# Attention with keys on partitions, the maximum as an added contraction row, and values beside ones

### Which function is being tuned?

```python
SEQ, CTX_LEN, MLA_HEADS, QK_NOPE, QK_ROPE, V_DIM = 1024, 256, 8, 64, 32, 64
ATTN_SCALE = (QK_NOPE + QK_ROPE) ** -0.5
...
        s_nope = jnp.einsum('bqhd,bkhd->bhqk', qn_b, kn_all)
        s_rope = jnp.concatenate([
            jnp.einsum('bqhr,bkr->bhqk', qr0_b, kr_ctx),
            jnp.einsum('bqhr,bkr->bhqk', qrr_b, kr_lat)],
            axis=-1)
        p = jax.nn.softmax((s_nope + s_rope).astype(jnp.float32) * ATTN_SCALE, axis=-1)
        return jnp.einsum('bhqk,bkhd->bqhd', p.astype(v_all.dtype), v_all)
```

### What does the change do?

The unit of attention becomes a pass: one head and 512 queries, sixteen passes of ten steps, each step one tile of 128 keys. Scores come out with keys on partitions, 128 x 512, in the same three products of parts. Ahead of each pass, a first product of the high parts alone, with queries on partitions, gives the row maxima (five pieces a pass, woven into the pass before). The maxima are transposed and written, negated, into a 97th row of the queries' tile; the keys' tile has ones there, so that the product subtracts the maximum. The exponentials are used as they stand as the moving operand of one plain single-precision product a step, whose weights are 64 value columns beside 64 columns of ones: the output holds values (transposed) in 64 partitions and the sums in the other 64. VectorE takes the reciprocal of the sums and multiplies, straight into the tile that the output projection reads. The transposes of the probabilities, their copies, and the transposes of the outputs are gone. ScalarE writes the high parts of queries and keys in VectorE's place. GpSimd sets the constant rows, after the pooling, and rotates the first head's queries after that. Some tiles and the order of the expert slots move in memory, and the loads of the output projection's weights are spread over the attention.

```diff
...
-UNITS = HEADS * LT
+PASSES = 2 * HEADS
+STEPS = PASSES * NT
+LAG = 2
+RING = 3
 TAP_FIRST = 2
-TAP_STEP = 45
+TAP_END = 126
+MAX_AT = {0: -1, 1: 0, 3: 1, 5: 2, 7: 3}
+SHIFT_AT = NT - 1
+VALUES_AT = NT + 4
+PREP_AT = {"q": (0, 1, 2, 3), "kn": (1, 3, 5), "qraw": (6, NT + 2), "qrot": (8, NT + 5)}
...
+        O_LO = OB + 6656
+        O_QK = O_LO + 4 * NT * P
+        QT_lo = [part(O_QK + 3328 * n, 2 * SEQ, 2) for n in range(2)]
+        KT_lo = [part(O_QK + 3328 * n + 2 * SEQ, KEYS) for n in range(2)]
+        V = cut(OE, NT * HEADS * VD, NT)
+        V_one = [cut(O_LO + NT * P * n, NT * P, NT) for n in range(2)]
...
+                if kind == "shift":
+                    g = name[1]
+                    pe.wait_ge(max_ready, g + 1)
+                    for u in range(4):
+                        mm = nc.tensor.transpose(o[:, u * P:(u + 1) * P], top[:, g % 2, u:u + 1].to_broadcast([P, P]), ident)
...
-            def scores(i):
-                h, qt = i // LT, i % LT
-                if i == LT:
+            def row_pass(g, u):
+                h, half = g // 2, g % 2
+                p, n = h % 2, (NT // 2) * g + u + 1
+                if h == 1:
                     pe.wait_ge(odd_rope, 2)
-                if qt == 0:
-                    for name, _ in prep_slots(h):
-                        if name[0] != "q":
-                            slot_cleared(pe, name)
-                if i >= 2:
-                    pe.wait_ge(probs_ready, i - 1)
-                qs = slice(qt * P, (qt + 1) * P)
-                lat = 0 if i % 2 == 0 else 3
+                for named, _ in prep_slots(h):
+                    if named[0] == "kn" or (named[0] != "q" and named[-1] == half):
+                        kept_high(pe, named)
+                if n >= 1:
+                    pe.wait_ge(row_max, n)
+                at = 4 * half * P
+                if u < 0:
+                    for t in range(4):
+                        mm = nc.tensor.matmul(bank(t // 2, CTX, CTX * (t % 2)), QT_hi[p][0:HD, 1, at + t * P:at + (t + 1) * P],
+                                              KT_hi[p][0:HD, 0:CTX], start=True, stop=True)
+                else:
+                    for n in range(2):
+                        mm = nc.tensor.matmul(bank(n), QT_hi[p][0:HD, 0, at + u * P:at + (u + 1) * P],
+                                              KT_hi[p][0:HD, CTX + 512 * n:CTX + 512 * (n + 1)], start=True, stop=True)
+                mm.then_inc(row_scores, 1)
+            def scores(s):
+                g, t = s // NT, s % NT
+                h, half = g // 2, g % 2
                 p = h % 2
-                def product(o, rotated, keys):
-                    q_hi, q_lo = QT_hi[p][0:HD, rotated, qs], QT_lo[p][0:HD, rotated, qs]
-                    k_hi, k_lo = KT_hi[p][0:HD, keys], KT_lo[p][0:HD, keys]
-                    nc.tensor.matmul(o, q_hi, k_hi, start=True, stop=False)
-                    nc.tensor.matmul(o, q_hi, k_lo, start=False, stop=False)
-                    return nc.tensor.matmul(o, q_lo, k_hi, start=False, stop=True)
-                for n in range(2):
-                    product(bank(lat + n), 1, slice(CTX + 512 * n, CTX + 512 * (n + 1)))
-                if i >= 1:
-                    pe.wait_ge(probs_ready, i)
-                product(bank(2, 256, 256 * (i % 2)), 0, slice(0, CTX)).then_inc(scores_ready, 1)
-            def values(i, first, last):
-                h = i // LT
-                if first == 0:
-                    for part in range(3):
-                        slot_cleared(pe, ("P", i, part))
-                    if i >= 1:
-                        pe.wait_ge(O_kept, i)
-                for t in range(first, last):
-                    key = (t + CT) % NT if i % 2 == 0 else t
-                    mm = nc.tensor.matmul(bank(7, VD), probsT[:, i % 2, t, :], V[:, key, h * VD:(h + 1) * VD],
-                                          start=t == 0, stop=t == NT - 1)
-                if last == NT:
-                    mm.then_inc(O_ready, 1)
...
+                if t == 0:
+                    slot_cleared(pe, ("shift", g))
+                    for named, _ in prep_slots(h):
+                        if named[0] == "kn" or (named[0] != "q" and named[-1] == half):
+                            slot_cleared(pe, named)
+                    if g == 0:
+                        pe.wait_ge(presets, 1)
+                if s >= 2:
+                    pe.wait_ge(probs_ready, s - 1)
+                o = bank(BANK_S[s % 2])
+                keys, cols = slice(t * P, (t + 1) * P), slice(512 * half, 512 * (half + 1))
+                raw = int(t < CT)
+                q_hi, q_lo = QT_hi[p][0:HD + 1, raw, cols], QT_lo[p][0:HD + 1, raw, cols]
+                k_hi, k_lo = KT_hi[p][0:HD + 1, keys], KT_lo[p][0:HD + 1, keys]
+                nc.tensor.matmul(o, k_hi, q_hi, start=True, stop=False)
+                nc.tensor.matmul(o, k_lo, q_hi, start=False, stop=False)
+                nc.tensor.matmul(o, k_hi, q_lo, start=False, stop=True).then_inc(scores_ready, 1)
+            def values(s):
+                g, t = s // NT, s % NT
+                h = g // 2
+                o = bank(BANK_O[g % 2])
+                if t == 0 and g >= 2:
+                    pe.wait_ge(O_kept, g - 1)
+                pe.wait_ge(probs_ready, s + 1)
+                if t == 0 and g % 2 == 0:
+                    pe.wait_ge(value_kept, h + 1)
+                nc.tensor.matmul(o, V_one[h % 2][:, t, :], prob[s % RING], start=t == 0, stop=t == NT - 1).then_inc(values_done, 1)
+            for u in range(-1, 4):
+                row_pass(0, u)
+            slot(("shift", 0), "a")
+            for s, named in enumerate(slots_at):
+                g, t = s // NT, s % NT
+                for name, b in named:
+                    if name[0] == "shift":
+                        slot(name, b)
+                if s < STEPS:
+                    scores(s)
+                if t in MAX_AT and g + 1 < PASSES:
+                    row_pass(g + 1, MAX_AT[t])
+                for name, b in named:
+                    if name[0] != "shift":
+                        slot(name, b)
+                if LAG <= s < STEPS + LAG:
+                    values(s - LAG)
...
+                if kind in SPLIT:
+                    high_half(name, o).then_inc(split_high, 1)
+                    return
+                if kind == "shift":
+                    p, half = (name[1] // 2) % 2, name[1] % 2
+                    ins = nc.scalar.activation(QT_hi[p][HD:HD + 1, :, 512 * half:512 * (half + 1)],
+                                               o[HD:HD + 1, :].unsqueeze(1).to_broadcast([1, 2, 512]), ACT.Copy, scale=-1.0)
...
-            def exp(i):
-                act.wait_ge(nmax_ready, i + 1)
-                if i >= 2:
-                    b, n = slot_no[("P", i - 2, 2)]
-                    act.wait_ge(filled[b], n)
-                    b, n = slot_no[("P", i - 2, 1)]
-                    act.wait_ge(filled[b], n)
-                if i >= 4:
-                    act.wait_ge(O_kept, i - 3)
-                at = KEYS * (i % 2)
-                nc.scalar.activation(probs[:, i % 2, :], psum[:, at:at + KEYS], ACT.Exp, bias=nmax[:, 2 + i % 2:3 + i % 2],
-                                     scale=SCALE, accum_out=rsum[:, i % 4:i % 4 + 1]).then_inc(probs_ready, 1)
...
+            def exp(s):
+                act.wait_ge(scores_ready, s + 1)
+                if s >= RING:
+                    act.wait_ge(values_done, s - RING + 1)
+                nc.scalar.activation(prob[s % RING], bank(BANK_S[s % 2]), ACT.Exp, scale=SCALE).then_inc(probs_ready, 1)
+            def value_half(h):
+                if h >= 2:
+                    act.wait_ge(values_done, 2 * NT * (h - 1))
+                nc.scalar.copy(V_one[h % 2][:, :, 0:VD], V[:, :, VD * h:VD * (h + 1)]).then_inc(value_kept, 1)
...
+                if kind in ("qraw", "qrot"):
                     _, h, m = name
-                    rot, cols = int(kind == "qrot"), slice(512 * m, 512 * (m + 1))
-                    ins = two_parts(QT_hi[h % 2][0:HD, rot, cols], QT_lo[h % 2][0:HD, rot, cols], o[0:HD, :])
+                    kept_high(dve, name)
+                    raw, cols = int(kind == "qraw"), slice(512 * m, 512 * (m + 1))
+                    ins = nc.vector.tensor_tensor(QT_lo[h % 2][0:HD, raw, cols], o[0:HD, :],
+                                                  QT_hi[h % 2][0:HD, raw, cols].bitcast(F32), ALU.subtract)
                 elif kind == "kn":
                     _, h, m = name
+                    kept_high(dve, name)
                     w = min(512, KEYS - 512 * m)
                     cols = slice(512 * m, 512 * m + w)
-                    ins = two_parts(KT_hi[h % 2][0:NOPE, cols], KT_lo[h % 2][0:NOPE, cols], o[0:NOPE, 0:w])
-                elif kind == "O":
-                    _, p, m = name
-                    if p == 0:
-                        dve.wait_ge(pdif_ready, 2)
```

(230 more changed lines are left out.)

50 lines of the change are left out of this document (11 added, 39 removed).

### What does the profiler show before the change?

How to read it: one execution, slowest core, us unless ns; L and a number is a source line. 1 busy time by engine, 2 the same in 40 slices (tenths; PEclk the granted TensorE clock), 3 DMA queues, 4 the chain that set the end, 5 groups by cost and what they waited for, 6 DMA issues and landing times.

```text
span 1550.8 us, 24970 instructions
## 1 busy us (share of the span) xinstructions
PE 1423.3 (92%) x8773; PEld 1121.5 (72%) x8774; DVE 892.1 (58%) x1783; ACT 420.8 (27%) x844; POOL 364.3 (23%) x515
## 2 busy tenths in 40 slices
PE   4999998999999989999999899999999999999950
PEld 1654457878988878744434588899988989999950
DVE  5238648888788776344518655545454545454446
ACT  0221033334333335211210133313232232232212
POOL 1001036010000100034320033333332333333337
PEclk9999998999999999999999999999999999999985
DMA  9715410000000001340151799959699798885453
GB/s 320 285 55 169 157 45 1 1 1 1 1 1 1 1 1 48 118 181 28 41 203 55 258 295 337 339 112 303 168 345 287 221 291 241 259 251 108 95 138 160
DMA packets 132191, 229.64 MB, mean 148 GB/s; under 512 B 6269, under 2 KB 99830, under 8 KB 132086
## 3 DMA queue, kind: packets, MB, share of 16 engines
q1 hardware_dynamic: 116262, 170.67, 31.7%
q0 software_dynamic: 15872, 58.20, 15.9%
HBM read 187.96 MB, written 42.47 MB: 149 GB/s over the span
## 4 chain that ended last, share of the span: by engine, by line
PE 59%; DMA 21%; DVE 10%; issue 3%; POOL 2%; DVEq 1%; ACT 1%; SPq 1%; POOLq 0%; ACTq 0%
DMA acc_rows<-arena,id_out 19%; PE psum L633 9%; PE psum L1285 6%; PE psum L524 6%; PE psum L1134 5%; PE psum L644 4%; PE psum L548 4%; PE psum L1177 3%; PE psum L1122 3%; PE psum L1265 2%; PE psum L1267 2%; PE psum L1266 2%; DVE nmax L1642 2%; DVE arena L1523 2%; DVE arena L905 2%
## 5 line engine op out<-in xcount | busy, mean ns | idle before, releaser
L633 PEld LDWEIGHTS psum<-arena 128*128 128x128 f32 x2432 | 277.6, 193 | 13.5 <-issue 9.8
L633 PE MATMUL psum<-arena 128*128 128x128 f32 x2432 | 280.6, 276 | 5.7 <-issue 4.0
L905 DVE SCALAR_TENSOR_TENSOR arena<-psum,w_now,gates 128x512 f32<-128x512 f32 x108 | 76.1, 746 | 187.9 <-DMA acc_rows<-arena,id_out 168.3
L644 PE MATMUL psum<-parts 128*128 128x512 f32 x648 | 163.2, 401 | 15.0 <-DVE parts L898 14.9
L1285 PE MATMUL psum<-arena 128*128 128x64 f32 x1280 | 158.7, 272 | 0.0
L1285 PEld LDWEIGHTS psum<-arena 128*128 128x128 f32 x1280 | 154.9, 194 | 0.5 <-issue 0.5
L644 PEld LDWEIGHTS psum<-parts 128*128 128x128 f32 x648 | 118.3, 189 | 41.2 <-DVE parts L898 18.5
L1642 DVE TENSOR_REDUCE nmax<-psum 128x1 f32<-128x1280 f32 x64 | 95.3, 1488 | 52.6 <-PE psum L1267 52.4
L696 ACT ACTIVATE arena<-psum 128x128 f32<-128x128 f32 x108 | 29.9, 277 | 350.7 <-PE psum L633 350.7
L633 PEld LDWEIGHTS psum<-arena,arena_b 128*128 128x128 f32 x1024 | 116.2, 192 | 3.5 <-issue 2.9
L633 PE MATMUL psum<-arena,arena_b 128*128 128x128 f32 x1024 | 117.2, 275 | 1.0 <-issue 1.0
(11 more groups left out here) (255 smaller groups left out, 2126.0 us busy)
## 6 DMA issues: line engine op xcount, KB each, us to landing
arena<-in_exp_wg SPq DMA_DIRECT2D x24, 1024.0 KB, 8.1
arena<-in_exp_wu SPq DMA_DIRECT2D x24, 1024.0 KB, 12.0
arena<-in_exp_wd SPq DMA_DIRECT2D x24, 1024.0 KB, 15.4
arena<-in_ada_w SPq DMA_DIRECT2D x19, 1024.0 KB, 5.2
arena_b<-in_exp_wg SPq DMA_DIRECT2D x8, 1024.0 KB, 8.9
arena_b<-in_exp_wu SPq DMA_DIRECT2D x8, 1024.0 KB, 11.9
arena_b<-in_exp_wd SPq DMA_DIRECT2D x8, 1024.0 KB, 15.4
arena_b<-in_ada_w SPq DMA_DIRECT2D x5, 1024.0 KB, 12.3
```

The source lines that it names most:

```text
L633: mm = nc.tensor.matmul(bank(f, P, m * P), w[:, k, f * P:(f + 1) * P], xeT[:, k, :], start=k == 0, stop=k == KD - 1)
L644: mm = nc.tensor.matmul(bank(4 + h), a[:, k, :], w[:, k, HALVES[h]], start=k == 0 and term == 0, stop=k == 1 and term == 2)
L905: ins = stt(ye[:, HALVES[h]], bank(4 + h), w_now[:, 0:1], gates[:, 1, HALVES[h]], ALU.mult, ALU.mult)
```

### What were the times without the change?

| | |
|---|---|
| device time, median of 3 runs | 1550.19 us (1547.45 to 1551.8) |
| span of the profiled execution | 1550.8 us |
| TensorE busy | 1423.3 us (92%) |
| TensorE weight loads | 1121.5 us (72%) |
| VectorE busy | 892.1 us (58%) |
| ScalarE busy | 420.8 us (27%) |
| GpSimd busy | 364.3 us (23%) |

### Faster or slower?

New time over old: 0.9954, so close to no change.

The kernel takes 1543.87 us (median of 7 runs, 1538.1 to 1547.07) against 1550.19 us before. The ratio is 0.9954, with a 95% interval from 0.9937 to 0.997: it is faster, by some 6 to 7 us, where 32 us were forecast. The profiled execution has a span of 1541.0 us, 9.8 us less than before.

| stretch of the profiled execution | before | after | difference |
|---|---|---|---|
| start to first score product of attention | 229.71 us | 238.35 us | +8.6 |
| from there to the output projection | 421.73 us | 401.24 us | -20.5 |
| from there to the end | 899.4 us | 901.4 us | +2.0 |

The account below looks back on a forecast made before the run. TensorE was taken to bound attention: 418 us before, less 373 for sixteen passes of 23.3, 10 for the first maxima and 3 for the end, saves about 32 us. Forecast 1518 us, between 1496 and 1545.

Parts of the forecast that it names:

- TensorE sets the pace: Attention: TensorE bounds it, 26.1 us for four units before; a new pass takes 23.3 us, 18.3 of them products.
- VectorE stays just below that: Attention: VectorE's reductions, taps, differences and division need some 16 us a pass, less than TensorE's time.
- The other side: Attention: a reciprocal of several us puts VectorE at 20 us a pass, kernel 1580 us; chance of slower 0.08.
- The sum of the saving: Attention stage: 418 us before, less 373 for sixteen passes, 10 for first maxima and 3 for the end, saves about 32.
- the maxima of the first pass: Start of attention: five turns of product and reduction in sequence with nothing to hide behind, some 10 us.
- The later stages only shift: Stages after attention: they should only move in time; no size was given.

### Why was the prediction wrong?

The kernel came out 0.46% faster, where 2% was forecast. The main cause is VectorE, in two places: the reciprocal was priced at 0.7 us and takes 3.36, and the projections ahead of attention, for which the forecast had no term, became longer. The division of a pass is one reciprocal of 64 x 512 that takes 3.36 us, and standing in one block in VectorE's order it holds back the clearing of a slot bank (a PSUM bank that the small products between the steps use) and the maxima that TensorE waits for: with ones written in its place, attention was 21.0 us shorter (379.5 against 400.5 us from the first maximum to the output projection); with the same division cut into four pieces at four steps it was 15.8 us shorter, and the kernel took 1527.18 us. And the pooling, which the change moves on GpSimd from beside the first units of attention to beside the projections, slows VectorE's sums of the adaLN weights there from a mean of 485 to 1013 ns, so that TensorE stands and attention starts 8.6 us late: with the pooling put back alone the kernel took 1531.72 us.

Where 32 us were forecast, the profiled executions differ by 9.8. By the traces 21.0 us went to the reciprocal, 5.9 to the later first maximum (239.13 against 233.28 us; it follows the first product sooner than before, so it is less late than the 8.6 us of that product) and 2.0 to the stages behind attention; 6.5 came back, since without the reciprocal attention is shorter than was summed.

Point by point:

- *TensorE sets the pace; a pass needs 18.3 us of products and 4.3 of slots, against 26.1 us for four units of before.* This held for the products, and nearly for the sum. A step of three products of parts and one of values and ones takes 1.56 us, as priced from the rows of before; the slots were not measured by themselves. Counted with a cheap division, 386 us had been forecast from the first maximum to the output projection; with ones in place of the reciprocal it was 379.5 us. That is in part luck: the sixteen passes and the end took 365.9 us (from the first scores at 253.55 to the output projection at 619.42) where 376 were forecast, and the maxima ahead of them more than forecast.
- *VectorE stays just below that, with a division at some 0.7 us an instruction.* This is the term that was mis-sized: 3.36 us instead of 0.7. The reciprocal of one column in the kernel before (155 ns) could not show the price per column. And the test that was made, VectorE's sum against TensorE's, was the wrong one: VectorE was not full (busy for 229.3 of the 300 us from 280 to 580), and the time was lost all the same, by order.
- *The other side: if the reciprocal takes several us, TensorE waits 4 us more a pass, and the kernel takes 1580 us.* The condition came true, its price did not: 21.0 us over sixteen passes are 1.3 us a pass. VectorE was busy for 273 us over the sixteen passes, 17 us a pass and not the 20 named there, and TensorE did not wait in each pass: it waited for a maximum four times and for a slot's clearing three times (waits of more than 1 us), 14.6 us in all (2.1 us with ones in place of the reciprocal), and 4.3 us at the end of the stage.
- *The sum of the saving has no term ahead of attention but the maxima of the first pass, some 10 us.* This step failed on the order of GpSimd's work. The diff moves the pooling ahead of the first head's rotation; that looked free, as GpSimd was idle in the projections. It was not: the first score product came at 238.35 us instead of 229.71. The exposed maxima took 14.5 us (238.35 to the first scores at 252.80), 2.2 of them for writing the maxima into the 97th row behind the five turns.
- *The later stages only shift.* They did within 2.0 us, and 1.7 of these belong to the reciprocal as well: the first 32 instructions of the output projection took 15.68 us instead of 13.99, behind TensorE's wait of 4.3 us for the last division. The granted clock was 0.90 there (639.5 to 656 us), against 1.00 in the kernel before; with ones in place of the reciprocal, behind a wait of 1.6 us, they took 13.98 us at 1.00.

The Trainium skill, page "SBUF — State Buffer", section "Who interferes with whom", states that a VectorE instruction with two SBUF inputs contends with a GpSimd instruction that reads SBUF. Its section "Summary: rules for kernel authors" states that the second one to issue is then blocked until the first finishes. The trace agrees: a sum with both inputs in SBUF, begun at 164.63 us, took 2.53 us instead of 0.50 beside an addition of the pooling that began at 164.53 and took 2.34, while the row maxima, read from PSUM, took 1225 ns both with the pooling beside them and without.

What is left open: the pooling put back and the division in four were run each alone, not together. With the pooling put back the median fell by 12.2 us and the profiled span by 7.4; the difference is not traced.

### What carries over to other kernels?

An engine with time to spare can still hold the busiest one: look not only at its sum, but at the longest single instruction in its order and at what stands right behind it, and cut or spread that instruction. Work that is moved into an engine's idle time is not free if it slows a neighbour, as the pooling on GpSimd doubled the time of VectorE's sums; look up in the trace what runs there at that moment, and how many SBUF inputs it has. Price an operation by a row with as many columns as the new one has, not by a one-column row of the same name.

### What did the runs show of the hardware?

VectorE's reciprocal is long by columns: 3359 ns for 64 x 512 and 959 ns for 64 x 128, so 6.25 ns a column, where a product of the same sizes (683 and 283 ns) takes 1.04 ns a column. The Trainium skill, page "VectorE: DVE Perf Modes", section "First, the fixed hardware budget", states that the reciprocal runs on iterative divide operations with a repeat count of 8. No run here shows that count; the ratio measured here is 6.

VectorE's sums of 128 x 256 with both inputs in SBUF grew from a mean of 485 to 1013 ns beside GpSimd's pooling, the convolution's taps of 128 x 1024 from 1276 to 1830 ns, and an instruction on 128 x 4 from 161 to 2329 ns.

After 6.6 us in which TensorE stood waiting, its granted clock was 0.76 from 172 to 181 us (a mean between 2.4 and 1.2 GHz), and the sixteen products behind the wait took 9.96 us instead of 6.87: the wait cost about 3 us more than itself. Behind the wait of 4.3 us at the end of attention the clock was 0.90, and 32 instructions took 15.68 us; behind one of 1.6 us it was 1.00, and they took 13.98.
